# A hybrid attention / GLA / RWKV step on one core: the second branch's gates and output projection move into the merge stage as rounded products, and next layer's modulation tiles into the FFN

**Profile.** The page is one execution under the profiler, slowest core; times in us unless marked ns, Lnnn a source line. Parts: engine busy times, 40 slices in busy tenths (PEclk is TensorE's granted clock), DMA queues, the critical chain, the costliest instruction groups (busy, mean ns, idle before and its releaser), DMA issues.

```text
span 2052.2 us, 38879 instructions
## 1 busy us (share of the span) xinstructions
PE 1824.7 (89%) x16851; PEld 1554.5 (76%) x16851; DVE 1029.8 (50%) x1829; ACT 741.3 (36%) x1299; POOL 149.6 (7%) x325
## 2 busy tenths in 40 slices
PE   5899897868798799999989989888688879999998
PEld 3899455546475798999989975555566669899998
DVE  1436438887443455334342444597684355543332
ACT  2333444333232435333243443523342343433321
POOL 2000000034020000000000000000522000000000
PEclk8899999989898899999999999999898989999999
DMA  7443321202207443443443432311022233344432
GB/s 261 163 124 113 102 95 50 85 2 64 84 27 246 142 126 95 131 133 95 127 147 97 133 97 89 114 58 47 2 79 70 84 108 123 103 124 125 117 114 87
DMA packets 267936, 214.48 MB, mean 105 GB/s; under 512 B 7225, under 2 KB 259544, under 8 KB 267512
## 3 DMA queue, kind: packets, MB, share of 16 engines
q1 hardware_dynamic: 264816, 204.41, 32.7%
q0 software_dynamic: 2736, 7.54, 1.2%
q10 hardware_dynamic: 216, 0.06, 0.0%
HBM read 209.10 MB, written 2.88 MB: 103 GB/s over the span
## 4 chain that ended last, share of the span: by engine, by line
PE 58%; DVE 10%; ACT 3%; issue 3%; DMA 1%; ACTq 0%; POOL 0%; DVEq 0%; POOLq 0%
PE bank L559 10%; PE bank L564 10%; PE bank L560 10%; PE bank L618 4%; PE bank L1176 3%; PE bank L1174 3%; PE bank L1175 3%; PE bank L984 2%; PE bank L624 1%; DVE gate L2064 1%; PE bank L615 1%; PE bank L993 1%; PE bank L926 1%; PE bank L518 1%; DMA ring<-in_w_ada_dram 1%
## 5 line engine op out<-in xcount | busy, mean ns | idle before, releaser
L560 PE MATMUL bank<-scr_rounded 128*128 128x384 f32 (+1 forms) x1376 | 465.7, 338 | 0.0
L559 PE MATMUL bank<-scr_rounded 128*128 128x384 f32 x704 | 241.8, 343 | 39.2 <-ACT scr_rounded L1360 19.2
L560 PEld LDWEIGHTS bank<-scr_rounded 128*128 128x128 f32 (+1 forms) x1376 | 261.9, 190 | 1.0
L564 PE MATMUL bank<-scr_rounded 128*128 128x384 f32 x704 | 231.6, 341 | 0.0
L1804 DVE TENSOR_TENSOR scr_rounded<-ring,scr_rounded 128x2048 fp32r<-128x2048 f32 (+1 forms) x66 | 140.6, 2131 | 177.0 <-ACT scr_rounded L1349 176.2
L559 PE MATMUL bank<-scr_rounded,gate_rounded 128*128 128x384 f32 (+1 forms) x672 | 225.3, 335 | 2.6 <-DVE scr_rounded L1804 2.6
L564 PE MATMUL bank<-scr_rounded,gate_rounded 128*128 128x384 f32 (+1 forms) x672 | 225.2, 335 | 0.0
L1804 DVE TENSOR_TENSOR scr_rounded<-ring,gate_rounded 128x2048 fp32r<-128x2048 f32 (+3 forms) x66 | 134.7, 2041 | 121.8 <-ACT gate_rounded L1349 121.3
L618 PE MATMUL bank<-h,ring 128*128 128x384 f32 x512 | 192.3, 514 | 1.3 <-ACT mg L1341 1.3
L1349 ACT ACTIVATE scr_rounded<-ring 128x2048 fp32r<-128x2048 f32 (+1 forms) x66 | 117.9, 1786 | 150.8 <-PE bank L564 84.7
L559 PEld LDWEIGHTS bank<-scr_rounded 128*128 128x128 f32 x704 | 136.3, 194 | 43.0 <-issue 41.0
(11 more groups left out here) (379 smaller groups left out, 3184.2 us busy)
## 6 DMA issues: line engine op xcount, KB each, us to landing
ring<-in_w_in_dram SPq DMA_DIRECT2D x56, 1024.0 KB, 5.4
ring<-in_w_ada_dram SPq DMA_DIRECT2D x48, 1024.0 KB, 5.3
ring<-in_w_ffn_in_dram SPq DMA_DIRECT2D x88, 512.0 KB, 4.9
ring<-in_w_ffn_out_dram SPq DMA_DIRECT2D x32, 704.0 KB, 4.5
ring<-in_w_out_dram SPq DMA_DIRECT2D x8, 1024.0 KB, 4.9
ring<-in_w_po_a_dram SPq DMA_DIRECT2D x4, 1024.0 KB, 6.0
ring<-in_w_po_b_dram SPq DMA_DIRECT2D x4, 1024.0 KB, 6.4
ring<-in_w_po_c_dram SPq DMA_DIRECT2D x4, 1024.0 KB, 5.0
```

The costliest lines, as they stand in the source:

```text
L559: pe.matmul(o, w_hi[:, k, :], right[0][k], start=k == 0, stop=False)
L560: pe.matmul(o, w_lo[:, k, :], right[0][k], start=False, stop=False)
L564: ins = pe.matmul(o, w_hi[:, k, :], right[1][k], start=False, stop=k == nk - 1)
```

**Starting point.**

| | us |
|---|---|
| median of 3 runs | 2055.25 |
| lowest, highest | 2050.95, 2056.38 |
| the profiled execution's own time | 2054.59 |
| its span in the profile | 2052.2 |
| TensorE (PE) busy | 1824.7, 89% |
| VectorE (DVE) busy | 1029.8, 50% |
| ScalarE (ACT) busy | 741.3, 36% |
| PE's share of the chain that ended last | 58% |
| DVE's, ACT's, DMA's share of it | 10%, 3%, 1% |
| mean granted TensorE clock | 0.949 |

**Computes.**

```python
mod = (silu(cond) @ w_ada + b_ada)                 # "ada": 24 chunks of 256 columns per layer
h = rms_norm(x, g_mix) * (1 + sc1) + sh1
p = h @ w_in                                       # the last 3 x 1024 columns are the gates
...                                                # o_a, o_b, o_c: the three mixers, 512 wide
gates = sigmoid(p[..., OFF_GATE:]).reshape(B, T, 3, D_MODEL)
merged = (gates[..., 0, :] * (o_a @ w_po_a) + gates[..., 1, :] * (o_b @ w_po_b)
          + gates[..., 2, :] * (o_c @ w_po_c))
x = x + gt1 * (merged @ w_out)
h2 = rms_norm(x, g_ffn) * (1 + sc2) + sh2
gu = h2 @ w_ffn_in
x = x + gt2 * ((silu(gu[..., :D_FF]) * gu[..., D_FF:]) @ w_ffn_out)
```

**Patch.**

- The six gate tiles 2 to 7 and all eight output tiles of branch 1 leave the side work of RWKV and become rounded products of the merge stage. Branch 1's gates 0 and 1 leave the side work of GLA and run as fp32 products behind RWKV's barrier, ahead of the merge stage's first rounded product.
- The eight `ada` tiles of the next layer leave RWKV and run between the FFN's first products (first layer only).
- RWKV keeps eight `ada` tiles of its own layer as side work, with fewer steps per `fill`.
- Five more weight chunks per layer are split, branch 1's mixer output is split too, and the gates have places of their own instead of `gtmp`.

```diff
--- before.py
+++ after.py
@@ -127,7 +127,6 @@
         par = sb("par", [128, L, 128])
         mod = sb("mod", [128, L, 48, 2])
         modrow = sb("modrow", [128, 2, 256])
-        gtmp = sb("gtmp", [128, 2, T])
         sc1 = sb("sc1", [128, KD, 2])
         sc2 = sb("sc2", [128, KD, 2])
         scond = sb("scond", [128, 2, KD])
@@ -187,7 +186,9 @@
         mg_hi, mg_lo = arena_r[:, 0:8, :], mg_r
         src_hi, src_lo = arena_r[:, 14:18, :], arena_r[:, 19:23, :]
         squared = [h, arena[:, 23:31, :]]
-        last_gates = [pb[:, 4 + j, :] for j in range(4)] + [arena[:, 23 + j, :] for j in range(4)]
+        src1_hi, src1_lo = arena_r[:, 0:4, :], arena_r[:, 10:14, :]
+        gates1 = [arena[:, 26 + j, :] for j in range(8)]
+        last_gates = [pb[:, 4 + j, :] for j in range(4)] + [arena[:, 4 + j, :] for j in range(4)]
         ff_hi = [arena_r[:, NF + j, :] for j in range(12)] + [mg_r[:, j, :] for j in range(8)] + [take(T), gate_r[:, 7, :]]
         ff_lo = [arena_r[:, j, :] for j in range(NF)]
         take = area(4 * KD * T)
@@ -336,7 +337,7 @@
 
             return step, tells, empties, lambda: last, before
 
-        PER.update(zeroed=0, strips_clear=0, squares=8, rstd=2, padded=2, ffo_half=8, normed=16, h_hi=24, h_lo=24, src_hi=1, src_lo=1, mg_hi=8, mg_lo=8, ff_hi=NF, ff_lo=NF,
+        PER.update(zeroed=0, strips_clear=0, squares=8, rstd=2, padded=2, ffo_half=8, normed=16, h_hi=24, h_lo=24, src_hi=2, src_lo=2, mg_hi=8, mg_lo=8, ff_hi=NF, ff_lo=NF,
                    att_squares=1, att_rstd=5, att_normed=5, att_keys=1, att_queries=1, att_max=24, att_probs=24,
                    gla_abs=1, gla_log=1, gla_beta=1, gla_exps=1, gla_scaled=1, gla_x=14, gla_xe=14,
                    gla_z=14, gla_osq=4, gla_rstd=4, rw_lora=1, rw_kksq=4, rw_kkr=4,
@@ -354,8 +355,7 @@
                     eng.wait_ge(phase[other], l * NPHASE + k + 1)
 
 
-        FILLS = ((4, 4, 0, 2, 1, 1, 1, 0, 1, 1, 1, 2, 2, 2, 1, 1, 3, 2, 2, 2, 1, 3, 2, 2, 1, 1, 1, 2, 1, 1, 1, 2, 2, 2),
-                 (4, 4, 0, 2, 1, 1, 1, 0, 1, 1, 1, 2, 1, 1, 1, 1, 2, 2, 2, 1, 1, 2, 2, 2, 1, 1, 1, 2, 1, 1, 1, 2, 1, 1))
+        FILLS = (1, 0, 0, 1, 0, 0, 1, 0, 0, 0, 0, 1, 0, 1, 0, 0, 0, 1, 0, 1, 0, 0, 1, 0, 0, 0, 0, 0, 0, 0, 0, 0, 0, 0)
 
         def side_plan(l, k):
 
@@ -366,18 +366,13 @@
                 return [ada[0]] + [w for c in range(4) for w in (gate_of(0, 2 * c), gate_of(0, 2 * c + 1), ada[1 + c])]
             if k == 2:
                 po = [po_of(0, j) for j in range(8)]
-                return po[0:4] + [ada[5]] + po[4:8] + [ada[6], gate_of(1, 0), gate_of(1, 1), ada[7]]
+                return po[0:4] + [ada[5]] + po[4:8] + [ada[6], ada[7]]
             if k == 4:
-                return []
-            later = [("ada", l + 1, j) for j in range(8)] if l + 1 < layers else []
-            plan = []
-            for j in range(8):
-                plan.append(po_of(1, j))
-                if j < 6:
-                    plan.append(gate_of(1, j + 2))
-                if j % 4 == 3:
-                    plan += ada[8 + j - 3:8 + j + 1]
-            return plan + later
+                return [gate_of(1, j) for j in range(2)]
+            return ada[8:16]
+
+        def next_ada(l):
+            return [("ada", l + 1, j) for j in range(8)] if l + 1 < layers else []
 
         def chunk(work):
 
@@ -393,14 +388,19 @@
                 for work in side_plan(l, k):
                     if chunk(work) not in order:
                         order.append(chunk(work))
-            order += [(l, "gate", 8 + j) for j in range(4)] + [(l, "po", 4), (l, "po", 5)]
+            order += [(l, "gate", 5 + j) for j in range(3)] + [(l, "po", 2), (l, "po", 3)] + [(l, "gate", 8 + j) for j in range(4)] + [(l, "po", 4), (l, "po", 5)]
             order += [(l, "out", j) for j in range(4)]
-            order += [(l, "ffi", j) for j in range(NF)]
+            later = [chunk(work) for work in next_ada(l)]
+            order += later[0:1]
+            for j in range(NF):
+                order += [(l, "ffi", j)]
+                if j % 2 and later and j // 2 < 7:
+                    order += [later[j // 2 + 1]]
             order += [(l, "ffo", j) for j in range(16)]
 
 
         splits = [(l, name, j) for l, name, j in order
-                  if name in ("in", "gk", "inc", "out", "ffi", "ffo") or name == "gate" and j >= 8 or name == "po" and j >= 4]
+                  if name in ("in", "gk", "inc", "out", "ffi", "ffo") or name == "gate" and j >= 5 or name == "po" and j >= 2]
 
         def shaped(s, name, j):
 
@@ -619,9 +619,8 @@
                             if k % 2 and k < KD - 1:
                                 yield
                     else:
-                        src = (pa[:, 0:4, :], pb[:, 4:8, :])[work[2]]
                         for k in range(4):
-                            ins = pe.matmul(b[:, 0:T], w[:, k, 128 * (j % 4):128 * (j % 4) + 128], src[:, k, :], start=k == 0, stop=k == 3)
+                            ins = pe.matmul(b[:, 0:T], w[:, k, 128 * (j % 4):128 * (j % 4) + 128], pa[:, k, :], start=k == 0, stop=k == 3)
                             if k == 1:
                                 yield
                     ins.then_inc(fill_ready, 1)
@@ -1072,7 +1071,7 @@
                     b = item("A", "gnv", l, hp)
                     pe.matmul(b[:, 0:T], blocks, sq[hp], start=True, stop=True).then_inc(psum_ready, 1)
 
-                steps = iter(FILLS[l])
+                steps = iter(FILLS)
                 fill(next(steps))
                 pe.wait_ge(rwkv_in, 16 * (l + 1))
                 pe.wait_ge(*room())
@@ -1149,18 +1148,29 @@
                 finish(l, 3)
                 barrier(pe, "pe", l, 3)
 
+                side[0] = side_steps(side_plan(l, 4))
+                finish(l, 4)
+                for j in range(1, 4):
+                    proj(l, ("gate", 4 + j), [("A", ("gate1", l, 2 * j + i)) for i in range(2)], h_parts, ("h", l, 8) if j == 1 else None)
+                pe.wait_ge(S["src_lo"], told("src_lo", l, 1))
+                for j in range(2):
+                    proj(l, ("po", 2 + j), [("V", ("po1", l, 4 * j + i)) for i in range(4)], (tiles(src1_hi, 4), tiles(src1_lo, 4)))
                 for j in range(4):
-                    proj(l, ("gate", 8 + j), [("A", ("gate2", l, 2 * j + i)) for i in range(2)], h_parts, ("h", l, 8) if j == 0 else None)
-                pe.wait_ge(S["src_lo"], told("src_lo", l, 1))
+                    proj(l, ("gate", 8 + j), [("A", ("gate2", l, 2 * j + i)) for i in range(2)], h_parts)
+                pe.wait_ge(S["src_lo"], told("src_lo", l, 2))
                 for j in range(2):
                     proj(l, ("po", 4 + j), [("V", ("po2", l, 4 * j + i)) for i in range(4)], (tiles(src_hi, 4), tiles(src_lo, 4)))
                 for j in range(4):
                     proj(l, ("out", j), [("V", ("out", l, 2 * j + i)) for i in range(2)], (tiles(mg_hi, KD), tiles(mg_lo, KD)),
                          ("mg", l, 0) if j == 0 else None)
                 norm_sum(l, 1)
+                side[0] = side_steps(next_ada(l)) if next_ada(l) else iter(())
+                fill(1)
 
                 for j in range(NF):
                     proj(l, ("ffi", j), [("AV"[i], ("ffi", l, j, i)) for i in range(2)], h_parts, ("h", l, 16) if j == 0 else None)
+                    if j % 2:
+                        fill(1)
                 for j in range(8):
                     pe.wait_ge(*room())
                     b = item("V", "ffo", l, j)
@@ -1328,15 +1338,7 @@
                         A(modrow[:, j % 2, :], bank(*t)[:, 0:256], ACT.Copy).then_inc(*empties(*t))
                         continue
                     kind, l, br, j = t
-                    if br == 0:
-                        place = mg[:, j, :]
-                    elif br == 1:
-                        place = gtmp[:, j % 2, :]
-                        if j >= 2:
-                            act.wait_ge(S["branch_merged"], told("branch_merged", l, j - 1))
-                    else:
-                        place = last_gates[j]
-                        act.wait_ge(fill_ready, filled("po", l, 1, 7))
+                    place = mg[:, j, :] if br == 0 else gates1[j]
                     act.wait_ge(fill_ready, filled(*t))
                     A(place, bank(*t)[:, 0:T], ACT.Tanh, scale=0.5).then_inc(*empties(*t))
 
@@ -1720,10 +1722,20 @@
 
 
                 first_split = splits.index((l, "gate", 10))
+                split(first_split - 7)
+                split_h(l, 1)
+                split(first_split - 6)
+                A(src1_hi, pb[:, 4:8, :], ACT.Copy).then_inc(*tells("src_hi"))
+                for j in range(2, 8):
+                    side_work("gate1", l, j)
+                    act.wait_ge(psum_ready, filled("gate1", l, j))
+                    b = bank("gate1", l, j)
+                    A(gates1[j], b[:, 0:T], ACT.Tanh, scale=0.5).then_inc(*empties("gate1", l, j))
+                    if j % 2:
```

(32 more changed lines are left out.)

**Estimate beforehand.** The prediction took TensorE to bound the program nearly everywhere, RWKV included. Work leaving was to save 127 us and work arriving to cost 111 us, about 15 us less: 2041 us, with a range of 2002 to 2082.

**After the run.** Slower: a run takes 1.0% more time than it did.

The kernel became slower: 2076.11 us in the median of 4 runs (2072.76 to 2079.18) against 2055.82 us before (2050.95 to 2057.68, 4 runs), a ratio of 1.0102 with a 95% interval of 1.0081 to 1.0124. The forecast was 2041 us, faster.

What follows compares the result with a forecast made beforehand.

Steps and rivals of the forecast that it cites:

- TensorE bounds RWKV: In RWKV, TensorE, busy 191.3 of 243 and 176.3 of 226 us, sets the pace; added work costs most of its length.
- The windows taken for RWKV in the two layers: RWKV windows of 243 and 226 us; the first layer's stage, with eight ada tiles more, was taken as 17 us longer.
- 49 us back per layer from the 55.6 us of matmuls: In RWKV, removing six fp32 gates and eight output tiles, 55.6 us, gives back 49 us per layer, 98 in all.
- The two gates leaving GLA give back 12 us: In GLA, where VectorE sets part of the pace, removing two gates returns about half of their 11.1 us, 12 in all.
- The two gates cost 10 us ahead of the merge stage: Two fp32 gates fill TensorE's 9.44 us wait for the first split, yet cost about 5 us per layer, 10 in all.
- The merge stage and the FFN: Rounded tiles cost 41.8 us per layer, 84 in all; eight ada tiles give back 17 us in RWKV, cost 17 in FFN.
- The other side: RWKV's short dependent steps leave TensorE idle, clock below 0.88; some 33 us per layer return, about 2073 us; slower by over 0.3%: 0.32.

**Why the prediction was wrong.**

**The main cause.** The change takes fp32 side work out of RWKV, a stage of short dependent steps in which nearly half of it ran in TensorE's idle time, and puts it as rounded products into the merge stage, where TensorE is never idle. There it costs its whole length, 79.2 us in both layers together. Its leaving takes 111.2 us of matmuls out and gives back 65.4 us of RWKV (29.4 us in the second layer; 36.0 us in the first, that is 58.8 less the 22.8 us by which RWKV shrank when the ada tiles alone were moved). Two gates placed ahead of the merge stage lengthen the way into it by 15.7 us more. Two experiments isolate the move of the 14 tiles. With the ada tiles in the FFN, branch 1's first two gates in GLA and its other 14 tiles in RWKV the kernel took 2043.37 us, 0.9958 of the time before; with only these 14 tiles brought to the merge stage it took 2069.70 us, 1.0081 of the time before. That is 26.3 us for the move; in the traces RWKV became 58.3 us shorter and the merge stage 83.0 us longer. The step from 1.0081 to the change's 1.0102 is left for the two gates: these two intervals overlap, and putting the gates back gained some 4 to 6 us and not 15.7. With branch 1's tiles moved and the ada tiles left where they were, the kernel took 1.0123 times as long as before.

**TensorE bounds RWKV: wrong.** This was the step that failed. I read TensorE's busy share in RWKV, 191.3 of 243 and 176.3 of 226 us, as a bound, and took the 17 us between the two layers' stages, for eight more ada tiles, as the price of any work there. With all side work taken from between the steps RWKV took 210.5 and 210.8 us, its floor, and TensorE was idle for 70 us of it. By the trace's waits about 46 us of the idle time ended with work of VectorE, 12 to 14 us with ScalarE's and 8 us with the transfer of the mixer's state. The busy share was high because the side work had been measured out to fill these waits. The price of one more tile in a stage that is already full says nothing about what the first tiles cost. The second layer's eight ada tiles cost 2.0 us over the floor of 210.8 us, and the 14 tiles of branch 1 on top of them 29.4 us for 55.6 us of matmuls. The first of these is uncertain: the same code with eight ada tiles took 209.0, 212.8, 213.5, 214.2 and 218.4 us in five stages of three traces, so by these they cost between nothing and 8 us. They can have cost somewhat more, as the floor was measured at the lower clock, 0.79 and 0.78.

The Trainium skill, in "Perfetto Trace Analysis", section "Identifying the Most-Contended Engine", says that matmul busy time is no good measure of how near TensorE is to its limit, since pipelined matmuls look smaller in the trace; it would have one look at the busy share of the weight loads, beside another measure. This case's trace agrees with the warning, for another reason: TensorE was 80% busy and not the limit. The busy share of the weight loads was 57 and 60% in RWKV before and 99% in the merge stage.

**The windows taken for RWKV in the two layers: not the stages.** They began 33 and 24 us after the stages' first scan. Measured from that scan to the last head variance the stages took 267.8 and 242.2 us, so that eight more ada tiles went with 25.6 us and not 17. The line read for one ada tile, 1.89 us, fell at a granted clock of 0.50; another of the same chain took 1.02 us at 1.00.

**49 us back per layer from the 55.6 us of matmuls: mis-sized.** It was 36.0 and 29.4, so 65.4 us in place of 98. This term is 33 of the 35 us between the terms' sum, 16 us less (which the forecast rounded to 2041 us), and the measured 18.8 us more. The other errors nearly cancel, which is luck: some 19 us too hopeful for the gates and the small rest, some 16 us too dark for the ada tiles and the rounded tiles.

**The two gates leaving GLA give back 12 us: wrong.** They gave nothing. GLA took 108.0 and 107.6 us with them and 107.7 and 107.9 us without, as VectorE is the one that sets its pace: in the first layer TensorE's busy time fell by 10.6 us, from 90.8 to 80.1, while VectorE's stayed at 85.1, and TensorE's waits for VectorE grew by 10.7 us. I had granted VectorE "part" of it and taken half. With the gates brought back GLA took 109.7 and 108.1 us.

**The two gates cost 10 us ahead of the merge stage: 15.7 us.** They fell into the 9.44 us of idle time as predicted, but begin 4.8 us after the last product of RWKV (the stage's barrier stands between), and then run for 12.9 us where 11.1 was counted. In return the merge stage behind them starts at full clock.

**The merge stage and the FFN: right in kind, somewhat less in size.** The rounded tiles cost 79.2 us where 84 were predicted, and splitting five more chunks did not slow TensorE, which is 99% busy there. The eight ada tiles cost 11.8 us in the FFN and saved 22.8 in RWKV, where 17 was given for each; alone they make the kernel faster, with a ratio of 0.9958. The price from RWKV was too high for the FFN, where an ada tile's matmuls take 1.05 us at full clock and not 1.89.

**The other side was named.** It said that RWKV is a chain of short steps in which TensorE would idle and the clock fall, that some 33 us per layer would come back and the time be 2073 us; 32.7 on average came back and the time was 2076 us. Of the reasons given, idling is the one that the runs bear out: in the second RWKV TensorE was idle for 69.3 us in place of 45.2. The granted clock did fall, from 0.89 to 0.84 and 0.85, but can account for little. In one stretch of the same instructions a clock of 0.67 in place of 0.86 made 23.9 us into 26.1; at that rate, an estimate, the fall is worth 1 to 2 us per stage. With no side work between the steps the clock was 0.79 and 0.78, and RWKV took no longer, 210.5 and 210.8 us against 209.0 and 212.8. By the Trainium skill, "TensorE: Matmul & The Clock Gate", section "Terms", the penalty is about the time at reduced clock times the share of the clock then missing. Taken as a stage's length times what its mean clock lacks of 1, that is an estimate of 29 and 27 us of the two RWKV stages before and 33 and 32 us after, 9 us more in all. In the stretch just named the same rule gives an estimate of 5.3 us more where 2.3 were measured, so there the rule gives too much. Why the same code in the second RWKV once took 212.8 us and once 218.4 us stays open for all but these 2.3 us.

**What to carry to other kernels.**

Work that was placed between the steps of a dependent chain is cheaper than its length, so a move into a stage where the engine is always busy has to be won by what the move saves over the price of the gap, not over the length of the work; measure the floor of the chain once, by taking all side work out, and see how far the same code scatters before a few us over the floor are called a price. A high busy share in such a stage can be the filling itself. A cost per tile that is read from two layers with more and with still more side work is the price of the last tile, and removal is paid at the price of the first ones.

**What the runs showed of the hardware.**

Side work in one block, at the end of the stage and out of the steps' way, cost more than its matmuls. The first layer's took 109.4 us more than the 9.9 us of before, though its fp32 gates and output tiles make 55.6 us, its sixteen ada tiles 17 us at the rate of 1.05 us each, and the small products that turn their rows 15.4 us, 88 us in all. The clock was at 0.75 there, DMA's share of its engines at 0.61 against 0.27 before in RWKV, and TensorE waited 10.6 us for ada chunks, of 1 MB for 1 to 2 us of matmuls each. With the work spread over the stage, as before, it waited for them 0.2 us in the first layer and 5.9 us in the second.

Behind the two gates the merge stage began at full clock and ran at 1.00 in both layers; behind the 9.44 us of idle time it ran at 0.98 and 0.99, and was 2.6 and 1.3 us longer.

In a chain of short dependent steps the lower clock cost less than its share. A stretch of the same instructions took 23.9 us at a mean granted clock of 0.86 and 26.1 us at 0.67.
